# Attention weights turned by transposes after scaling, with the two maps added on VectorE, in place of 32-bit products

## The chip, the cores and the metric

One Trainium2 chip, the kernel as one program on 8 cores that don't talk to each other: each core computes 64 of the 512 latent tokens and writes its own slice. The time is device microseconds of the slowest core.

## The reference

One layer that feeds a differential attention branch and a gated linear recurrence from one normalised input (1024 wide, 512 latent tokens after 256 context tokens), gates and merges them. The part that the change touches is the attention weight of a head: two softmax maps of 64 queries by 768 keys, the second times a learned number, subtracted:

```python
s = jnp.einsum("bhmqd,bhmkd->bhmqk", qblk, k).astype(jnp.float32)
p = jax.nn.softmax(s, axis=-1)
w = p[:, :, 0] - lam * p[:, :, 1]
return jnp.einsum("bhqk,bhkd->bhqd", w.astype(v.dtype), v)
```

All inputs, weights and results are fp32.

## The kernel before

Every engine's program is written out by hand, with counting semaphores between them. PE multiplies fp32 data either as three products of rounded halves (`mm3`, high and low parts in a type that takes one pass, lines 445 to 447) or as a plain 32-bit product, which the trace shows as two instructions per tile.

The stage in question comes after the keys are made and the tokens of all six tiles are transposed (`hk`). Neither attention nor recurrence forms its values first: PE sums the normalised tokens with the weights of a head (`token_sums`, 18 matmuls of 512 columns per block of 128 channels) and multiplies those sums by the value weights later. The first loop runs d over 8 channel blocks for the recurrence (weights `ATh`, `ATl`), a second one over the same 8 blocks for the attention (weights `wTh`, `wTl`). The attention weights of head h are made during the first loop, which this text calls rounds 0 to 7:

- PE, round d: `scores(d)` (lines 739, 740) into PSUM banks 2, 3 or 4, 5; in round 6 sixteen one-column products that sum the gate values `gacc` over partitions (line 767, bank 7); `token_sums(d)`; `weights_T(d-1)` (line 748). The partitions of a score tile are 64 queries of the first map and 64 of the second. `weights_T` multiplies each of six 128x128 tiles of exponentials `E_` by a 128x64 matrix `cmat` that holds each row's coefficient twice over a selection, so one 32-bit product scales, subtracts the maps and turns the tile. It waits for `c_ready` (the matrix) and `wTl_ready` (head before read out of bank 6).
- VectorE, round d: the row maximum `softmax_max(d)` (line 1471), in rounds 0, 1, 3, 4 two instructions of the gate sums, `softmax_coef(d)` (reciprocal 1476, multiply 1477, `cmat` 1480), `wT_lo(d-1)` (line 1485), in rounds 0, 1, 3, 4 six more gate-sum instructions (lines 1237, 1238).
- ScalarE, round d: `softmax_exp(d)` (line 1094), `sum_copy(d)` (line 1104, PSUM to SBUF), `wT_hi(d-1)` (line 1110).
- After round 7: PE runs `scan_values(0)` (line 528, waits for `sum_copy(7)`), `weights_T(7)`, `scan_values(1)`, then the attention's token sums. VectorE and ScalarE each run their queue in order. SP only issues loads, in order, each behind the release of its buffer.

Of the kernel before, what the change touches and what calls it, by code (L numbers as in the profile page):

```python
# [15 lines left out]
F32 = mybir.dt.float32  # L16
F32R = mybir.dt.float32r
I32 = mybir.dt.int32
ALU = mybir.AluOpType
ACT = mybir.ActivationFunctionType  # L20
# [3 lines left out]
P = 128  # L24
D = 1024
KB = D // P
# [3 lines left out]
TOK = TL // CORES  # L30
NEAR = TL // 2 - TOK
FAR = TL // 2
TILES = T // P
HEADS = 8
# [36 lines left out]
FINISHED = ("hq", "q", "zH", "zA", "gA", "gH", "gv", "i", "wbh", "wo")  # L71
# [70 lines left out]
RAW, _turn = [], 0  # L142
# [29 lines left out]
def hybrid_layer(nc, a, out):  # L172
    with ExitStack() as ctx:
        def sem(name):
            return ctx.enter_context(nc.semaphore(name))

        top = [(nc.sbuf_base + 63) // 64 * 64]

        def place(name, shape, dt=F32, offset=None):
            size = 4  # L180
            for d in shape[1:]:
                size *= d
            if offset is None:
                offset = top[0]
                top[0] += (size + 31) // 32 * 32
            return nc.alloc_sbuf_tensor_at(name, shape, dt, offset=offset)
# [4 lines left out]
        wraw = [place(f"wraw{i}", [P, KB, UC]) for i in range(RING)]  # L191
        prod = place("prod", [P, 2, UC])
        qbd = place("qbd", [P, HEADS, P])
        hq = place("hq", [P, HO])
        hown = place("hown", [P, KB, 2, TOK], F32R)

        zg = {"zH": place("zH_out", [P, HO]), "zA": place("zA_out", [P, HO]), "gH": hq,
              "gA": small[:, SMALL["pairs"].start:SMALL["pairs"].start + HO]}
        ones = place("ones", [P, P])
        modT = place("modT", [P, 2 * KB, 2])  # L200
        gatev = place("gatev", [P, KB])
# [4 lines left out]
        epsv, lamv, gqs, gAs, lame = (vecs[:, 0:1], vecs[:, 1:2], vecs[:, 2:3], vecs[:, 3:4], vecs[:, 4:6])  # L206
# [4 lines left out]
        nmax = place("nmax", [P, HEADS])  # L211
        esum = place("esum", [P, HEADS])
        coef = place("coef", [P, HEADS])
        cmat = place("cmat", [P, 2, TOK])
        qdec = place("qdec", [P, 2, 2, TOK])
        qcum = place("qcum", [P, 2, TOK])

# [4 lines left out]
        wTh = place("wTh", [P, TILES, HO], F32R, offset=HT)  # L222
        wTl = place("wTl", [P, TILES, HO], F32R, offset=HT + 12288)
        sumH = place("sumH", [P, KB, HO], offset=HT + 24576)
        gacc = place("gacc", [P, 4, UC], offset=HT + 40960)
# [39 lines left out]
        yH = place("yH", [P, HO], offset=A0)  # L265
# [8 lines left out]
        E_ = place("E_", [P, 2, T], offset=top[0] - 6144)  # L274
# [13 lines left out]
        sq = place("sq", [P, HO], offset=KT + 16384)  # L288
# [10 lines left out]
        def two(i):  # L299
            return PS[:, i:i + 2, :].rearrange("p a b -> p (a b)")  # L300
# [30 lines left out]
        s_ready, max_ready, exp_ready, c_ready = sem("s_ready"), sem("max_ready"), sem("exp_ready"), sem("c_ready")  # L331
        wT_ready, wTh_ready = sem("wT_ready"), sem("wTh_ready")
        wTl_ready, zsig_ready = sem("wTl_ready"), sem("zsig_ready")
        gv_ready, o_copied = sem("gv_ready"), sem("o_copied")
        oss_ready, oroot_ready = sem("oss_ready"), sem("oroot_ready")
        y_ready, yh_ready, yl_ready = sem("y_ready"), sem("yh_ready"), sem("yl_ready")
# [104 lines left out]
        def _(pe):  # L441
# [77 lines left out]
            def scan_values(u):  # L519

                n = index("i", u)
                raw_wait(pe, n)
                if u == 0:
                    pe.wait_ge(own_free, FINISHED.index("i"))
                for cb in range(2):
                    o = slice((2 * u + cb) * TOK, (2 * u + cb + 1) * TOK)
                    for k in range(KB):
                        last = mm(ps[7][:, o], wraw[RAW[n]][:, k, cb * P:(cb + 1) * P], sumH[:, k, o],  # L528
                                  start=(k == 0), stop=(k == KB - 1))
                last.then_inc(plain_used, 1)  # L530

# [209 lines left out]

            def weights_T(h):

                pe.wait_ge(c_ready, h + 1)
                if h > 0:
                    pe.wait_ge(wTl_ready, h)
                for t in range(TILES):
                    last = mm(ps[6][:, t * TOK:(t + 1) * TOK], E_[:, h % 2, t * P:(t + 1) * P], cmat[:, h % 2, :],  # L748
                              start=True, stop=True)
                last.then_inc(wT_ready, 1)  # L750


# [5 lines left out]
            for d in range(KB):  # L758
                if d > 0:
                    scores(d)  # L760
                if d == 6:

                    pe.wait_ge(own_free, FINISHED.index("gv"))
                    pe.wait_ge(gacc_ready, 4)
                    for u in range(4):
                        for cb in range(2):
                            last = mm(ps[7][:, 2 * u + cb:2 * u + cb + 1], gacc[:, u, cb * P:(cb + 1) * P],
                                      ones[:, 0:1], start=True, stop=True)
                    last.then_inc(gv_ready, 1)
                token_sums(d, d, ATh, ATl)  # L770
                if d > 0:
                    weights_T(d - 1)

            def scan_norm():
                pe.wait_ge(o_copied, 1)
                mm(ps[2], ones[:], sq[:], start=True, stop=True).then_inc(oss_ready, 1)

            def attention_norm(i):
# [6 lines left out]
            def tail_product(what, u, k0=0, k1=KB):  # L785
# [18 lines left out]
                if k1 == KB:  # L804
                    last.then_inc(prod_ready, 1)

            pe.wait_ge(sum_copied, KB)
            scan_values(0)
            weights_T(HEADS - 1)
            scan_values(1)  # L810
            pe.wait_ge(wTh_ready, HEADS)
            pe.wait_ge(wTl_ready, HEADS)
# [58 lines left out]
        def _(act):  # L871
# [218 lines left out]
            def softmax_exp(h):  # L1090
                act.wait_ge(max_ready, h + 1)
                if h >= 2:
                    act.wait_ge(wT_ready, h - 1)
                link(f(E_[:, h % 2, :], two(2 + 2 * (h % 2))[:, 0:T], ACT.Exp, bias=nmax[:, h:h + 1],
                       accum_out=esum[:, h:h + 1]))
                act.sem_inc(exp_ready, 1)

            def sum_copy(n):
                act.wait_ge(sum_ready, n + 1)
                if n == KB:  # L1100

                    act.wait_ge(s_ready, HEADS)
                if n < KB:
                    f(sumH[:, n, :], ps[n % 2], ACT.Copy).then_inc(sum_copied, 1)
                else:
                    f(sumA[:, n - KB, :], ps[n % 2], ACT.Copy).then_inc(sum_copied, 1)

            def wT_hi(h):
                act.wait_ge(wT_ready, h + 1)
                f(wTh[:, :, h * TOK:(h + 1) * TOK], ps[6][:, 0:TILES * TOK].rearrange("p (t q) -> p t q", q=TOK),  # L1110
                  ACT.Copy).then_inc(wTh_ready, 1)

            for d in range(KB):
                softmax_exp(d)
                sum_copy(d)
                if d > 0:
                    wT_hi(d - 1)
            wT_hi(HEADS - 1)

            def scan_square():  # L1120

                act.wait_ge(plain_used, SCAN)
                f(sq[:], ps[7], ACT.Square).then_inc(o_copied, 1)

            def scan_root():
                act.wait_ge(oss_ready, 1)
# [74 lines left out]
        def _(dve):  # L1201
            link = Chain(dve, dve_chain)
            v = nc.vector
# [270 lines left out]
            def softmax_coef(h):  # L1474
                dve.wait_ge(exp_ready, h + 1)
                link(v.reciprocal(coef[:, h:h + 1], esum[:, h:h + 1]))
                link(v.tensor_tensor(coef[:, h:h + 1], coef[:, h:h + 1], lamv[:], ALU.mult))
                if h >= 2:
                    dve.wait_ge(wT_ready, h - 1)
                v.tensor_scalar(cmat[:, h % 2, :], c["sel"], coef[:, h:h + 1], None, ALU.mult).then_inc(c_ready, 1)  # L1480

            def wT_lo(h):
                dve.wait_ge(wTh_ready, h + 1)
                o = slice(h * TOK, (h + 1) * TOK)
                v.tensor_tensor(wTl[:, :, o], ps[6][:, 0:TILES * TOK].rearrange("p (t q) -> p t q", q=TOK),
                                wTh[:, :, o].bitcast(F32), ALU.subtract).then_inc(wTl_ready, 1)

            def gate_sums(us, ks):

# [11 lines left out]
            for d in range(KB):  # L1501
                softmax_max(d)
                if d in gate_parts:
                    us, k = gate_parts[d]
                    gate_sums(us, range(k, k + 1))
                softmax_coef(d)
                if d > 0:
                    wT_lo(d - 1)
                if d in gate_parts:
                    gate_sums(us, range(k + 1, k + 4))  # L1510
                elif d == 6:
                    dve.wait_ge(gv_ready, 1)
                    v.tensor_tensor(gatev[:], ps[7][:, 0:KB], c["bm"][:, 2 * KB:3 * KB], ALU.add).then_inc(own_free, 1)
            wT_lo(HEADS - 1)

            def scan_branch():
                dve.wait_ge(oroot_ready, 1)
                link(v.reciprocal(root[:], root[:]))
                link(v.scalar_tensor_tensor(yH[:], ps[7], c["gH"], root[:], ALU.mult, ALU.mult))
                dve.sem_inc(own_free, 1)  # L1520
                v.tensor_tensor(yH[:], yH[:], zg["zH"][:], ALU.mult).then_inc(y_ready, 1)

# [275 lines left out]
```

## Time and profile before

| | us |
|---|---|
| median of 3 runs | 535.26 |
| lowest, highest | 516.62, 537.02 |
| profiled execution | 521.09 |
| its span on the slowest core (core 4) | 519.4 |
| spans of the eight cores | 511.1 to 519.4 |

Busy in the span: PE 480.4 us (92%), DVE 314.7 (61%), ACT 226.3 (44%), POOL 70.0 (13%). A row of a timeline gives the start in us from the start of the span, the duration, the engine, the line, what is written and read, how many instructions were merged into the row, and in brackets how long the engine had been idle before it and what released it. In the chain of work a row is a piece of the path that ended last, so its duration is what it adds to the path, overlap taken off. PEclk is the clock granted to TensorE, 1.00 for 2.4 GHz and 0.50 for 1.2 GHz.

### The profile page before, as it was taken

To read this page: it belongs to the slowest core of one execution; us is meant where nothing else is said; L and a number is where in the kernel's file an instruction comes from. 1 tells how busy PE (TensorE), PEld (TensorE's weight loads), DVE (VectorE), ACT (ScalarE), POOL (GpSimd) and SP (SyncE) were. 2 spreads that over 40 slices of the span, in tenths; PEclk is the share of its full clock that TensorE was granted. 3 is DMA by queue.
4 is the path that set the end of the run, shared out by engine and by line. 5 is a ranking of instruction groups with operands and counts; after the bars stand their busy time and mean duration, and the time that the engine had idled before them with its cause. 6 is when DMAs were issued, how large, how long until landed. Compare 5 with 4: busy or idle time off the path is not lost.

```text
span 519.4 us, 8878 instructions; the slowest of 8 cores (511.1 to 519.4 us)
## 1 busy us (share of the span) xinstructions
PE 480.4 (92%) x3266; PEld 432.1 (83%) x3266; DVE 314.7 (61%) x487; ACT 226.3 (44%) x326; POOL 70.0 (13%) x80
## 2 busy tenths in 40 slices
PE   0986789799999999999999999998999999998897
PEld 0964579698998898989989999996888988797897
DVE  1678796857667798788295747475563201526751
ACT  4685755632543544434263635264323102435420
POOL 0100110000000000000569751432000000000000
PEclk9997999799999999999999999999999999999977
DMA  8997157443454434456222222200404284447900
GB/s 242 326 329 256 64 203 259 148 161 123 134 191 144 141 123 163 162 186 220 82 81 85 82 83 88 76 1 1 161 3 163 68 276 157 167 163 266 281 23 21
DMA packets 12746, 76.62 MB, mean 148 GB/s; under 512 B 1376, under 2 KB 1952, under 8 KB 5024
## 3 DMA queue, kind: packets, MB, share of 16 engines
q1 hardware_dynamic: 12704, 76.05, 43.1%
q8 instruction: 27, 0.44, 0.4%
q14 instruction: 15, 0.12, 0.1%
HBM read 75.79 MB, written 0.26 MB: 146 GB/s over the span
## 4 chain that ended last, share of the span: by engine, by line
PE 79%; DVE 6%; ACT 5%; issue 4%; DMA 3%; POOL 1%; POOLq 1%; ACTq 0%; DVEq 0%; SPq 0%
PE PS L445 15%; PE PS L446 15%; PE PS L447 15%; PE PS L460 4%; PE PS L461 4%; PE PS L607 3%; PE PS L528 3%; DVE wsplit L1213 3%; ACT wsplit L889 2%; PE PS L512 2%; DMA wraw_scan<-w_units 2%; PE PS L748 2%; PE PS L830 2%; PE PS L597 2%; PE PS L596 2%
## 5 line engine op out<-in xcount | busy, mean ns | idle before, releaser
L1213 DVE TENSOR_TENSOR wsplit<-wraw,wsplit 128x2048 fp32r<-128x2048 f32 (+1 forms) x52 | 103.6, 2000 | 37.6 <-ACT wsplit L889 36.1
L889 ACT ACTIVATE wsplit<-wraw 128x2048 fp32r<-128x2048 f32 (+1 forms) x52 | 85.8, 1651 | 9.2 <-DMA wraw<-w_units 9.2
L445 PE MATMUL PS<-hT,wsplit 128*128 128x512 f32 (+1 forms) x192 | 70.8, 369 | 2.3 <-DVE hT L1256 2.0
L447 PE MATMUL PS<-hT,wsplit 128*128 128x512 f32 (+1 forms) x192 | 69.0, 359 | 0.0
L446 PE MATMUL PS<-hT,wsplit 128*128 128x512 f32 (+1 forms) x192 | 69.0, 359 | 0.0
L445 PE MATMUL PS<-wsplit,hT 128*128 128x256 f32 x192 | 55.3, 288 | 0.0
L447 PE MATMUL PS<-wsplit,hT 128*128 128x256 f32 x192 | 54.3, 283 | 0.0
L446 PE MATMUL PS<-wsplit,hT 128*128 128x256 f32 x192 | 54.3, 283 | 0.0
L460 PE MATMUL PS<-wsplit,hown 128*128 128x256 f32 x192 | 47.1, 285 | 1.6 <-POOL hown L1613 1.6
L461 PE MATMUL PS<-wsplit,hown 128*128 128x256 f32 x192 | 46.1, 280 | 0.0
L445 PEld LDWEIGHTS PS<-hT,wsplit 128*128 128x128 f32 x192 | 37.0, 193 | 8.7 <-issue 3.7
L446 PEld LDWEIGHTS PS<-hT,wsplit 128*128 128x128 f32 x192 | 37.0, 193 | 5.4 <-issue 0.5
L447 PEld LDWEIGHTS PS<-hT,wsplit 128*128 128x128 f32 x192 | 36.9, 192 | 5.4
L460 PEld LDWEIGHTS PS<-wsplit,hown 128*128 128x128 f32 x192 | 36.2, 188 | 2.4 <-issue 2.0
L445 PEld LDWEIGHTS PS<-wsplit,hT 128*128 128x128 f32 x192 | 36.8, 191 | 0.3
L446 PEld LDWEIGHTS PS<-wsplit,hT 128*128 128x128 f32 x192 | 36.8, 192 | 0.0
L447 PEld LDWEIGHTS PS<-wsplit,hT 128*128 128x128 f32 x192 | 36.8, 192 | 0.0
L461 PEld LDWEIGHTS PS<-wsplit,hown 128*128 128x128 f32 x192 | 36.1, 188 | 0.2
L1031 ACT ACTIVATE raw<-PS 128x512 f32<-128x512 f32 x12 | 7.2, 599 | 50.7 <-PE PS L447 37.2
L902 ACT ACTIVATE prod<-PS 128x256 f32<-128x256 f32 (+1 forms) x42 | 15.8, 378 | 30.2 <-PE PS L803 17.3
L1390 DVE TENSOR_REDUCE ssn<-raw 128x8 f32<-128x512 f32 x12 | 8.2, 686 | 32.4 <-ACT raw L1032 32.4
L607 PE MATMUL PS<-rms_diag,xt 128*128 128x128 f32 x96 | 14.5, 316 | 13.1 <-DVE rms_diag L1263 12.8
(249 smaller groups left out, 1014.9 us busy)
## 6 DMA issues: line engine op xcount, KB each, us to landing
wraw<-w_units SPq DMA_DIRECT2D x49, 1024.0 KB, 6.0
wraw_scan<-w_units SPq DMA_DIRECT2D x6, 1024.0 KB, 5.4
wraw<-w_f SPq DMA_DIRECT2D x8, 512.0 KB, 3.5
wraw<-w_b SPq DMA_DIRECT2D x8, 512.0 KB, 3.5
xt<-tokens SPq DMA_DIRECT2D x3, 1024.0 KB, 12.0
wraw_more<-w_units SPq DMA_DIRECT2D x3, 1024.0 KB, 7.1
wraw_tail<-w_units SPq DMA_DIRECT2D x2, 1024.0 KB, 9.1
small<-small SPq DMA_DIRECT2D x1, 705.5 KB, 5.4
```

The costliest lines, as they stand in the source:

```text
L445: mm(dst, xh, yh, start=first, stop=False)
L446: mm(dst, xh, yl, start=False, stop=False)
L447: return mm(dst, xl, yh, start=False, stop=last)
L460: mm(dst, both(k), split_buffer(m)[:, 0, k, :], start=(k == 0), stop=False)
L461: last = mm(dst, both(k), split_buffer(m)[:, 1, k, :], start=False, stop=(k == KB - 1))
L512: last = mm(dst[:, j * TOK:(j + 1) * TOK], prod[:, o % 2, cb * P:(cb + 1) * P], c["sel"], start=True, stop=True)
L528: last = mm(ps[7][:, o], wraw[RAW[n]][:, k, cb * P:(cb + 1) * P], sumH[:, k, o], start=(k == 0), stop=(k == KB - 1))
L596: mm(dst, kf[:, s, f_at[t]], qdec[:, s, 0, :], start=True, stop=False)
L607: last = mm(two(b)[:, k * P:(k + 1) * P], xt[:, t, k * P:(k + 1) * P], rms_diag[:, t, :], start=True, stop=True)
L889: f(split_buffer(m)[:, 0, :, 0:w], raw_unit(n), ACT.Copy).then_inc(hi_ready, 1)
L902: f(prod[rows, o % 2, :], ps[3 + o % 2][rows, 0:UC], ACT.Copy).then_inc(prod_copied, 1)
L1213: v.tensor_tensor(s[:, 1, :, 0:w], raw_unit(n), s[:, 0, :, 0:w].bitcast(F32), ALU.subtract).then_inc(lo_ready, 1)
```

## The change

`weights_T` no longer multiplies. ScalarE scales the exponentials in place by the row's coefficient (`scale_exp`, after `softmax_exp`, before `sum_copy`); PE turns the six tiles with transposes into banks 6 and 7 (768 columns, the two maps side by side); ScalarE copies the second map's half out of PSUM (`wT_side`), VectorE adds the first map's half from PSUM to it (`wT_sum`, result in SBUF), and only then `wT_hi` and `wT_lo` follow, now from SBUF. `weights_T(h)` waits for the scaled exponentials of head h and the sum of head h-1. `cmat` goes. As bank 7 is taken, `scan_values` goes to bank 3, and the gate values to bank 2 and behind `weights_T(7)`; the wait on `own_free` moves from `scan_values` to `scan_norm`. `wsum` and `wside` lie over `hown`, which is dead by then.

```diff
+        wsum = place("wsum", [P, TILES, TOK], offset=HOWN)
+        wside = place("wside", [P, TILES, TOK], offset=HOWN + 1536)
...
                 raw_wait(pe, n)
-                if u == 0:
-                    pe.wait_ge(own_free, FINISHED.index("i"))
-                        last = mm(ps[7][:, o], wraw[RAW[n]][:, k, cb * P:(cb + 1) * P], sumH[:, k, o],
+                        last = mm(ps[3][:, o], wraw[RAW[n]][:, k, cb * P:(cb + 1) * P], sumH[:, k, o],
             def weights_T(h):
-                pe.wait_ge(c_ready, h + 1)
+                pe.wait_ge(scaled_ready, h + 1)
                 if h > 0:
-                    pe.wait_ge(wTl_ready, h)
+                    pe.wait_ge(wsum_ready, h)
                 for t in range(TILES):
-                    last = mm(ps[6][:, t * TOK:(t + 1) * TOK], E_[:, h % 2, t * P:(t + 1) * P], cmat[:, h % 2, :],
-                              start=True, stop=True)
+                    last = nc.tensor.transpose(two(6)[:, t * P:(t + 1) * P], E_[:, h % 2, t * P:(t + 1) * P], ident)
                 last.then_inc(wT_ready, 1)
             def scan_norm():
                 pe.wait_ge(o_copied, 1)
+                pe.wait_ge(own_free, FINISHED.index("i"))
+            def gate_values():
+                pe.wait_ge(exp_ready, HEADS - 1)
+                pe.wait_ge(gacc_ready, 4)
+                for u in range(4):
+                    for cb in range(2):
+                        last = mm(ps[2][:, 2 * u + cb:2 * u + cb + 1], gacc[:, u, cb * P:(cb + 1) * P],
+                                  ones[:, 0:1], start=True, stop=True)
+                last.then_inc(gv_ready, 1)
             scan_values(0)
             weights_T(HEADS - 1)
+            gate_values()
             scan_values(1)
...
+            def scale_exp(h):
+                act.wait_ge(c_ready, h + 1)
+                f(E_[:, h % 2, :], E_[:, h % 2, :], ACT.Copy, scale=coef[:, h:h + 1]).then_inc(scaled_ready, 1)
+            def wT_side(h):
+                act.wait_ge(wT_ready, h + 1)
+                if h > 0:
+                    act.wait_ge(wsum_ready, h)
+                maps_T = two(6)[:, 0:TILES * P].rearrange("p (t m q) -> p t m q", m=2, q=TOK)
+                f(wside[:], maps_T[:, :, 1, :], ACT.Copy).then_inc(side_ready, 1)
             def wT_hi(h):
-                act.wait_ge(wT_ready, h + 1)
-                f(wTh[:, :, h * TOK:(h + 1) * TOK], ps[6][:, 0:TILES * TOK].rearrange("p (t q) -> p t q", q=TOK),
-                  ACT.Copy).then_inc(wTh_ready, 1)
+                wT_side(h)
+                act.wait_ge(wsum_ready, h + 1)
+                f(wTh[:, :, h * TOK:(h + 1) * TOK], wsum[:], ACT.Copy).then_inc(wTh_ready, 1)
             for d in range(KB):
                 softmax_exp(d)
+                scale_exp(d)
                 sum_copy(d)
                 if d > 0:
                     wT_hi(d - 1)
...
-                link(v.tensor_tensor(coef[:, h:h + 1], coef[:, h:h + 1], lamv[:], ALU.mult))
-                if h >= 2:
-                    dve.wait_ge(wT_ready, h - 1)
-                v.tensor_scalar(cmat[:, h % 2, :], c["sel"], coef[:, h:h + 1], None, ALU.mult).then_inc(c_ready, 1)
+                v.tensor_tensor(coef[:, h:h + 1], coef[:, h:h + 1], lamv[:], ALU.mult).then_inc(c_ready, 1)
+            def wT_sum(h):
+                dve.wait_ge(side_ready, h + 1)
+                if h > 0:
+                    dve.wait_ge(wTl_ready, h)
+                maps_T = two(6)[:, 0:TILES * P].rearrange("p (t m q) -> p t m q", m=2, q=TOK)
+                v.tensor_tensor(wsum[:], maps_T[:, :, 0, :], wside[:], ALU.add).then_inc(wsum_ready, 1)
             def wT_lo(h):
-                v.tensor_tensor(wTl[:, :, o], ps[6][:, 0:TILES * TOK].rearrange("p (t q) -> p t q", q=TOK),
-                                wTh[:, :, o].bitcast(F32), ALU.subtract).then_inc(wTl_ready, 1)
+                v.tensor_tensor(wTl[:, :, o], wsum[:], wTh[:, :, o].bitcast(F32), ALU.subtract).then_inc(wTl_ready, 1)
                 softmax_coef(d)
                 if d > 0:
+                    wT_sum(d - 1)
                     wT_lo(d - 1)
```

## Rows read from the trace of the kernel before

**Rows 1.** The page: the chain that ended last, share of the span by engine.

```profile
PE 79%; DVE 6%; ACT 5%; issue 4%; DMA 3%; POOL 1%; POOLq 1%; ACTq 0%; DVEq 0%; SPq 0%
```

**Rows 2.** The chain in order of time, round 5 to 6: start us, us, what.

```profile
386.12 0.91 PE PS L739 x2
387.03 0.43 PE PS L740 x2
387.46 0.23 PE PS L445
...
391.62 1.28 PE PS L748 x12
...
394.25 1.68 PE PS L767 x16
```

**Rows 3.** Timeline of DVE, round 2 (columns as told above).

```profile
370.01 0.95 DVE L1471 TENSOR_REDUCE nmax<-PS 128x1 f32<-128x768 f32 x1
372.29 0.16 DVE L1476 RECIPROCAL coef<-esum 128x1 f32<-128x1 f32 x1 [1.33 <-ACTq L1096]
372.56 0.16 DVE L1477 TENSOR_TENSOR coef<-coef,vecs 128x1 f32<-128x1 f32 x1
...
373.40 0.56 DVE L1485 TENSOR_TENSOR wTl<-PS,wTh 128x384 fp32r<-128x384 f32 x1 [0.25 <-ACT wTh L1110]
373.98 0.96 DVE L1471 TENSOR_REDUCE nmax<-PS 128x1 f32<-128x768 f32 x1
```

**Rows 4.** Timeline of ACT, round 2.

```profile
371.11 0.90 ACT L1094 ACTIVATE E__113<-PS,nmax 128x768 f32<-128x768 f32 x1 [4.79 <-DVE nmax L1471]
...
372.32 0.60 ACT L1104 ACTIVATE sumH<-PS 128x512 f32<-128x512 f32 x1 [0.21 <-ACT E__113 L1094]
372.81 0.48 ACT L1110 ACTIVATE wTh<-PS 128x384 fp32r<-128x384 f32 x1
```

**Rows 5.** Timeline of DVE, rounds 3 to 5 (those with gate sums).

```profile
380.01 0.56 DVE L1485 TENSOR_TENSOR wTl<-PS,wTh 128x384 fp32r<-128x384 f32 x1 [2.89 <-ACT wTh L1110]
...
383.50 0.96 DVE L1471 TENSOR_REDUCE nmax<-PS 128x1 f32<-128x768 f32 x1 [0.17 <-DVE gacc L1238]
...
390.12 0.95 DVE L1471 TENSOR_REDUCE nmax<-PS 128x1 f32<-128x768 f32 x1
```

**Rows 6.** The chain in order of time: transposes of the token tiles before the stage.

```profile
339.98 5.25 PE PS L721 x48
```

**Rows 7.** Groups of instructions: busy us, mean ns | idle before.

```profile
L1088 ACT ACTIVATE ATh<-AT 128x1024 fp32r<-128x1024 f32 x3 | 3.2, 1051 | 0.0
```

**Rows 8.** Timeline, start and end of the stage.

```profile
364.29 1.45 PE L748 MATMUL PS<-cmat,E__113 128*128 128x64 f32 x12
...
366.43 0.56 DVE L1485 TENSOR_TENSOR wTl<-PS,wTh 128x384 fp32r<-128x384 f32 x1 [1.97 <-ACT wTh L1110]
...
408.12 3.74 PE L528 MATMUL PS<-sumH,wraw 128*128 128x64 f32 x32
```

**Rows 9.** Core 0: a PE row of the timeline, then windows (busy us, PE first).

```profile
481.46 1.19 PE L782 MATMUL PS<-sq,ones 128*128 128x256 f32 x2 [5.30 <-ACT sq L1137]
...
482.00:484.00 2.00, 2.00 (x10) 1.89 (x9) 1.02 (x3) 0.80 (x2) 0.00 (x0) 0.50 0.98 319
...
488.00:490.00 2.00, 2.00 (x19) 2.00 (x19) 2.00 (x2) 0.24 (x1) 0.00 (x0) 1.00 0.80 328
```

**Rows 10.** Core 7: the same.

```profile
480.71 1.03 PE L782 MATMUL PS<-sq,ones 128*128 128x256 f32 x2 [4.28 <-ACT sq L1137]
...
481.00:484.00 3.00, 3.00 (x14) 2.83 (x14) 1.91 (x4) 1.18 (x4) 0.00 (x0) 0.50 0.99 330
```

**Rows 11.** Core 4: the same.

```profile
480.63 0.67 PE L782 MATMUL PS<-sq,ones 128*128 128x256 f32 x2 [2.70 <-ACT sq L1137]
...
481.00:485.00 4.00, 4.00 (x35) 3.97 (x34) 2.91 (x4) 2.86 (x4) 0.00 (x0) 1.00 1.01 326
```

**Rows 12.** Spans and granted clock of the cores.

```profile
core 1: 516.5 us, clock 0.977
```

More of the change, by code:

```diff
@@ L194, in hybrid_layer @@
         hq = place("hq", [P, HO])
+        HOWN = top[0]
         hown = place("hown", [P, KB, 2, TOK], F32R)
+        wsum = place("wsum", [P, TILES, TOK], offset=HOWN)
+        wside = place("wside", [P, TILES, TOK], offset=HOWN + 1536)
         zg = {"zH": place("zH_out", [P, HO]), "zA": place("zA_out", [P, HO]), "gH": hq,
@@ L213, in hybrid_layer @@
         coef = place("coef", [P, HEADS])
-        cmat = place("cmat", [P, 2, TOK])
         qdec = place("qdec", [P, 2, 2, TOK])
@@ L333, in hybrid_layer @@
         wTl_ready, zsig_ready = sem("wTl_ready"), sem("zsig_ready")
+        scaled_ready, wsum_ready, side_ready = sem("scaled_ready"), sem("wsum_ready"), sem("side_ready")
         gv_ready, o_copied = sem("gv_ready"), sem("o_copied")
@@ L760, in _ @@
                     scores(d)
[L761 to L769, printed above, removed]
                 token_sums(d, d, ATh, ATl)
@@ L1122, in scan_square @@
                 act.wait_ge(plain_used, SCAN)
-                f(sq[:], ps[7], ACT.Square).then_inc(o_copied, 1)
+                f(sq[:], ps[3], ACT.Square).then_inc(o_copied, 1)
             def scan_root():
@@ L1510, in _ @@
                     gate_sums(us, range(k + 1, k + 4))
-                elif d == 6:
-                    dve.wait_ge(gv_ready, 1)
-                    v.tensor_tensor(gatev[:], ps[7][:, 0:KB], c["bm"][:, 2 * KB:3 * KB], ALU.add).then_inc(own_free, 1)
+            wT_sum(HEADS - 1)
             wT_lo(HEADS - 1)
+            dve.wait_ge(gv_ready, 1)
+            v.tensor_tensor(gatev[:], ps[2][:, 0:KB], c["bm"][:, 2 * KB:3 * KB], ALU.add).then_inc(own_free, 1)
             def scan_branch():
@@ L1518, in scan_branch @@
                 link(v.reciprocal(root[:], root[:]))
-                link(v.scalar_tensor_tensor(yH[:], ps[7], c["gH"], root[:], ALU.mult, ALU.mult))
+                link(v.scalar_tensor_tensor(yH[:], ps[3], c["gH"], root[:], ALU.mult, ALU.mult))
                 dve.sem_inc(own_free, 1)
```

## The prediction

> **What bounds the kernel now.** I read the page's chain first: TensorE (PE) carries most of the path [rows 1]. The edit lies in the stage from about 352 to 417 us, so I read its chain piece by piece. For eight heads d, PE runs `scores(d)`, `token_sums(d)`, `weights_T(d-1)` with no wait between: scores 0.91 + 0.43 = 1.34 us, token sums from 387.46 to 391.62 = 4.16 us, the twelve 32-bit products of `weights_T` 1.28 us, in all 6.78 us a round; the sixteen one-column products of the gate values cost another 1.68 us in round 6 [rows 2]. So PE sets this stage. What counts next is how much slack the other two engines have. Their work is one loop through both: maximum (VectorE), exponential (ScalarE), coefficient (VectorE), `sum_copy` and `wT_hi` (ScalarE), `wT_lo` (VectorE), next maximum. The DVE and ACT rows of round 2 show that loop with no wait on PE: from the maximum at 370.01 to the next at 373.98, 3.97 us [rows 3, 4]. Where the gate sums stand between `wT_lo` and the next maximum it is longer: 380.01 to 383.50 = 3.49 us for that part in round 3, and 383.50 to 390.12 = 6.62 us for the whole of round 4 [rows 5]. Against PE's 6.78 the second loop has 2.8 us of slack in a plain round, 0.16 us in round 4 and none in round 3 (`wT_lo` comes 3.39 us behind the maximum there at the earliest, as worked out below, and 3.39 + 3.49 = 6.88). That slack is what the change spends.
>
> **The change part by part.**
>
> PE: twelve products a head become six transposes. This form is in the trace: 48 transposes of 128x128 in 5.25 us, 0.109 us each [rows 6], so 6 x 0.109 = 0.66 us instead of 1.28: 0.62 less a head, 5.0 over eight. The gate values move from round 6 to behind `weights_T(7)`; 1.68 us either way. There the chain hi and lo of head 7 runs beside them and `scan_values(1)`; with that cover gone nothing changes on PE. `scan_values` only changes its bank; the wait on `own_free` moves to `scan_norm`, whose release is long there.
>
> The second loop, in a plain round, counted from the start M of the maximum. Before: reciprocal at +2.28, multiply at +2.55 for 0.16, so the coefficient is there at +2.71 [rows 3]; `sum_copy` at +2.31, `wT_hi` 0.49 later, `wT_lo` 0.59 after that, at +3.39 (0.48 of work and 0.11 of handing over), the next maximum 0.58 on [rows 3, 4]. After: the small product `cmat` goes. ScalarE must wait for the coefficient: VectorE hands over in 0.15 us (370.01 + 0.95 to 371.11), so the scaling starts at +2.86. Its price isn't in the trace; the exponential of the same 128x768 takes 0.90 [rows 4], a copy of 128x1024 from SBUF 1.05 [rows 7]; I take 0.93, near the first, and 0.10 of overlap with the next instruction as `sum_copy` has it (0.60 long, next after 0.49). `sum_copy` at +3.69, the side copy at +4.18 (0.49 long, the price of `wT_hi`), VectorE's sum at +4.78 (0.56, the price of `wT_lo`, also PSUM and SBUF), `wT_hi` at +5.49 (0.50: it now reads SBUF; ends 0.48 and 1.05), `wT_lo` at +6.10 (0.56 as before), the next maximum at **+6.68**. That is 2.71 us more than 3.97, and more than PE's new round of 1.34 + 4.16 + 0.66 = 6.16. Half of it (1.38) is the scaling in front of `sum_copy`, half the side copy and the sum. Queued behind ScalarE's new wait for the coefficient is `sum_copy(d)`, which PE needs only for `token_sums(d+2)`, a round later; queued behind VectorE's wait for the side copy is the whole rest of its round.
>
> The rounds with gate sums: round 3 takes 6.10 + 3.49 = 9.59, round 4 6.62 + 2.71 = 9.33.
>
> Where it starts: `weights_T(0)` still starts at 364.29 [rows 8]; its six transposes take 0.66 and are seen some 0.25 later, at 365.2; ScalarE's scaling and `sum_copy` of head 1 end about 365.4, so side copy, sum, hi put `wT_lo(0)` at 367.3 against 366.43, and the maximum of round 2 at 370.9 instead of 370.01. Then the maxima come at 377.6 (round 3), 387.2, 396.5, 403.2 and 409.9 (round 7). `sum_copy(7)` starts 3.69 later, at 413.6, and ends at 414.2; `scan_values(0)` waits for it and starts at 414.3. Before, it started at 408.12, right behind `weights_T(6)` [rows 8]. So the stage is **6.2 us late** at that point, in spite of PE's savings.
>
> What PE shows meanwhile: `weights_T(h)` now waits for the sum of head h-1, at +5.34 of a round. PE alone would reach it at 382.8, 389.0, then 398.8, 408.1; the sums are there at 382.9, 392.5, 401.9, 408.6. Waits of 3.5 and 3.1 us in front of `weights_T(4)` and (5), and 5.0 us in front of `scan_values(0)`.
>
> Behind it: `weights_T(7)` 0.6 less, the gate values 1.7 more (they left round 6). At the first attention sum the shift is 6.2 - 0.6 + 1.7 = **7.3 us**. The side chain of head 7 takes 2.6 us beside 5.3 us of PE work, so it's hidden. SP's loads behind it wait for PE's own progress (`plain_used`, `sum_ready`), so the tail moves as a whole. The gate weights' last loads follow the gate sums, under 1 us later in the first half, and what they load is used no earlier than that.
>
> The clock. Where PE had sat idle for 5.30 us (core 0) its granted clock was 0.50 afterwards, the lower of its two levels (1.2 of 2.4 GHz), and 2 us held 10 matmuls instead of the 19 at 1.00 [rows 9]; after 4.28 us (core 7) it was 0.50 too [rows 10]; after 2.70 us (core 4) it stayed at 1.00 [rows 11]. The 5.0 us wait in front of `scan_values(0)` is like the first two. Core 0's clock is back at 1.00 some 6.5 us after that wait ended [rows 9], so at most about 3 us are lost there; core 7 has 3 us at 0.50 [rows 10], 1.5 lost. I take **2.0 us** on the path (ends 0 and 3).
>
> The waits of 3.5 and 3.1 lie between the rows. If the clock falls there too, PE loses up to 3.0 us of a block that has 3.1 to spare before the second loop releases it: nothing to add, 1 us at most. The Trainium skill (TensorE: Matmul & The Clock Gate, "HAM oscillation") says that a loop which waits on something else each round falls to half rate each round and pays each time; it speaks against this change. By that rule all three waits cost, and the time would be 1 to 2 us above mine; this case's trace agrees for the waits of 4.28 and 5.30 us and not for the one of 2.70.
>
> **Sum.** 7.3 + 2.0 = 9.3 us on the profiled execution of 521.1 us (span 519.4): 530.4, so **530 us**. The median of the runs shown is 535.3, above the profiled one, and the fastest 516.6; a run like the median would be at 544.6, one like the fastest at 523.9 without the clock's term. And the cores differ: the one next to the slowest had 516.5 [rows 12].
>
> **The rivals.**
>
> 1. The second loop binds and the clock falls before `scan_values(0)`: +9.3, 530 us. Chance 0.50. For it: rounds 3 and 4 have next to no slack [rows 5].
> 2. It binds, the clock holds: +7.3, 528 us, 0.20. It decides by whether the last wait stays under some 3 us.
> 3. PE stays the bound (the other side): the new ScalarE and VectorE steps fit in the old idle time. For it: ScalarE sat idle 4.79 us before an exponential [rows 4]. Against it: that idle time is the wait for the loop's other half. It needs a plain round of 6.16 or less and the two gated rounds made up, 6.2 us less over the loop: then 5.0 us of transposes come off, less 0.3 because `sum_copy(7)` still gates `scan_values(0)`: 516 us. Chance 0.08.
> 4. The loop is dearer than that: the ends of the unknown prices (scaling 1.05, hi 0.7) and 0.1 more at each new handing over make 0.65 us a round, over six rounds 4 us: 534 us; with the clock down after each wait 536. Chance 0.15.
> 5. The loop as summed, and the clock down after all three waits, with a block of 5.5 us beside each held at 0.50 for longer than its 3.1 us of cover: 1 to 2 us more, 532 us. Chance 0.05. This is what the page on the clock gate, named above, would have.
> 6. Anything else 0.02.
>
> **How the numbers follow.** The range runs from 524 (loop alone, fastest run) to 545 (full sum, median run); it leaves out rival 3 and little else. About 2% is what a measurement of this kernel tells from no change: 10.4 us, that is 531.5. Rivals 4 and 5 and a third of rival 1 lie above it: slower 0.37. A gain of 10 us isn't to be had, as PE saves 5.0: faster 0.02. Within 2%: 0.61.
>
> **What the profile after would show.** `weights_T` as 48 transposes of about 0.11 us; PE waits of about 3 us before two of them with VectorE's sum as releaser, and 5 us before `scan_values(0)` on `sum_copy`; maxima 6.7 us apart in plain rounds and 9.3 to 9.6 in the gated ones; the first attention sum about 7 us later (or 9 with the clock at 0.50 behind the wait). I'm wrong if PE shows no wait there, or if maxima stay under 6.2 us apart.

## The result and the profile after

| | before | after |
|---|---|---|
| median, us | 526.71 (4 runs) | 533.22 (4 runs) |
| lowest, highest | 516.62, 537.02 | 531.98, 534.38 |
| profiled execution | 521.09 | 533.04 |
| spans of the eight cores | 511.1 to 519.4 | 526.9 to 531.5 |

The ratio is 1.0305, with a 95% interval of 1.0258 to 1.0353: the change makes the kernel 3% slower, on 517 us about 16 us. Some executions of a program on eight cores are disturbed on one die (cores 0 to 3 or 4 to 7): ratios leave those out, so this one is larger than that of the medians in the table, and of kernels that were disturbed on cores 0 to 3 in every execution this text gives no ratio and reads cores 4 to 7.

From the page of the kernel after, in the same columns as the page of before:

```profile
span 531.5 us, 8822 instructions; the slowest of 8 cores (526.9 to 531.5 us)
...
PE 483.6 (91%) x3218; PEld 432.6 (81%) x3218; DVE 317.2 (60%) x487; ACT 236.7 (45%) x342; POOL 70.0 (13%) x80
...
PEclk9997999799999999999999999999997569999899
...
PE 70%; DVE 9%; ACT 9%; issue 6%; DMA 4%; POOL 1%; ACTq 0%; DVEq 0%; SPq 0%; POOLq 0%
```

PE is busy 3.2 us longer with 48 instructions fewer, which fits a lower clock, not more work: the PEclk line has a "756" at slices 31 to 33, 399 to 438 us. And the chain leaves PE: 70% of it where there was 79% [rows 1], with VectorE and ScalarE at 9% each. Both answer to a step of the prediction.

The loop first. Timeline of the slowest core (core 3): rounds 3, 4, 5 and 6 by VectorE's maxima, then one plain round piece by piece on VectorE and ScalarE, then what PE waited for.

```profile
377.34 0.95 DVE L1485 TENSOR_REDUCE nmax<-PS 128x1 f32<-128x768 f32 x1
...
386.89 0.96 DVE L1485 TENSOR_REDUCE nmax<-PS 128x1 f32<-128x768 f32 x1 [0.17 <-DVE gacc L1252]
...
396.20 0.95 DVE L1485 TENSOR_REDUCE nmax<-PS 128x1 f32<-128x768 f32 x1
...
402.73 0.95 DVE L1485 TENSOR_REDUCE nmax<-PS 128x1 f32<-128x768 f32 x1
405.02 0.16 DVE L1490 RECIPROCAL coef<-esum 128x1 f32<-128x1 f32 x1 [1.33 <-ACTq L1098]
405.29 0.16 DVE L1491 TENSOR_TENSOR coef<-coef,vecs 128x1 f32<-128x1 f32 x1
407.51 0.56 DVE L1498 TENSOR_TENSOR wsum<-PS,wside 128x384 f32<-128x384 f32 x1 [2.07 <-ACT wside L1119]
408.80 0.56 DVE L1503 TENSOR_TENSOR wTl<-wsum,wTh 128x384 fp32r<-128x384 f32 x1 [0.72 <-ACT wTh L1124]
409.27 0.95 DVE L1485 TENSOR_REDUCE nmax<-PS 128x1 f32<-128x768 f32 x1
...
405.54 0.94 ACT L1112 ACTIVATE E__114<-E__114,coef 128x768 f32<-128x768 f32 x1 [0.71 <-DVE coef L1491]
406.39 0.58 ACT L1106 ACTIVATE sumH<-PS 128x512 f32<-128x512 f32 x1
406.86 0.48 ACT L1119 ACTIVATE wside<-PS 128x384 f32<-128x384 f32 x1
408.17 0.53 ACT L1124 ACTIVATE wTh<-wsum 128x384 fp32r<-128x384 f32 x1 [0.82 <-DVE wsum L1498]
...
392.38 0.85 PE L749 MATMUL PS<-small,E__114 128*128 128x128 f32 x6 [3.00 <-DVE wsum L1498]
...
401.68 1.51 PE L749 MATMUL PS<-small,E__114 128*128 128x128 f32 x6 [2.97 <-DVE wsum L1498]
...
413.75 6.41 PE L529 MATMUL PS<-sumH,wraw 128*128 128x64 f32 x32 [2.26 <-ACT sumH L1106]
```

A plain round takes 409.27 - 402.73 = 6.54 us where it took 3.97 [rows 3]; round 3 takes 9.55 and round 4 9.31. The side copy and the sum stand in VectorE's queue between the multiply and `wTl`, and the whole rest of the round stands behind them. PE now waits twice for the sum, 3.00 and 2.97 us, and once for `sum_copy(7)`.

Then the end of the stage, in the chain of work of core 3 (start, us it adds to the path, engine, line; L529 is `scan_values`, L749 the six transposes, L804 the gate values, L448 to L450 the attention's token sums):

```profile
413.75 6.41 PE PS L529 x32
420.16 1.28 PE PS L749 x6
421.44 3.20 PE PS L804 x16
424.64 6.93 PE PS L529 x32
431.57 0.53 PE PS L448
...
435.32 0.23 PE PS L448
```

and the same stretch in windows (us, busy time of PE, PEld, DVE, ACT and POOL, then PEclk, DMA share, GB/s):

```profile
412.00:414.00 2.00, 0.25 (x3) 0.28 (x3) 0.00 (x0) 1.80 (x3) 0.00 (x0) 1.00 0.00 0
414.00:416.00 2.00, 2.00 (x14) 2.00 (x13) 1.12 (x2) 0.52 (x1) 0.00 (x0) 0.61 0.00 0
416.00:418.00 2.00, 2.00 (x11) 2.00 (x11) 0.00 (x0) 0.00 (x0) 0.00 (x0) 0.50 0.00 0
...
432.00:434.00 2.00, 2.00 (x6) 1.56 (x5) 0.00 (x0) 0.00 (x0) 0.00 (x0) 0.50 0.90 328
434.00:436.00 2.00, 2.00 (x8) 1.58 (x7) 0.00 (x0) 0.00 (x0) 0.00 (x0) 0.77 1.04 319
436.00:438.00 2.00, 2.00 (x11) 1.63 (x10) 0.00 (x0) 0.45 (x1) 0.00 (x0) 1.00 0.47 180
```

This is where most of the time went. Every PE piece behind the wait takes nearly twice its price at full clock: `scan_values(0)` 6.41 us (3.74 as a row of before, [rows 8]), six transposes 1.28 (0.66 at 0.109 each), the gate values 3.20 (1.68, [rows 2]), `scan_values(1)` 6.93. The granted clock is 0.50 from 416 to 434, through all of the narrow work and into the token sums, whose pieces cost 0.43 us and fall to 0.23 about 3.7 us after the first of them. All eight cores show it: their waits in front of `scan_values(0)` are 2.2 to 4.7 us, and the mean clock of the stretch behind them is 0.50 to 0.53.

To see where 16 us lie I cut each core's path at three instructions that every kernel here has: the first of `scores(0)`, of `scan_values(0)`, and of the attention's token sums, and the end of those sums. In us; the range is over the cores:

| stretch | before | after | added, mean of 8 cores |
|---|---|---|---|
| A: `scores(0)` to `scan_values(0)` | 55.5 | 60.7 | 5.1 |
| B: to the first attention sum | 8.5 | 17.4 to 18.2 | 9.2 |
| C: to the end of these sums | 41.0 | 42.6 to 43.5 | 1.9 |

The sum is 16.2 us. In B the edit itself adds 1.0 (gate values 1.7 more, transposes 0.6 less), so 8.2 us of it are the clock, and all of C's 1.9: **about 10 us for the clock, 6 for the edit**. The time behind C, up to PE's last instruction, isn't longer than before (51.6 to 55.3 us against 51.7 to 58.8); on the mean it is 2.3 us shorter, so in these two traces the spans grew by 14.1 us and not by 16.2.

### The profile page after: what moved, and what is told of

It is laid out like the page before. It is cut to its first block, busy times and chain, and to the rows that moved or that the text cites. A ratio compares the mean times of both kernels' runs of the same rounds, so it can differ in the third digit from the quotient of the medians.

```text
span 531.5 us, 8822 instructions; the slowest of 8 cores (526.9 to 531.5 us)
## 1 busy us (share of the span) xinstructions
PE 483.6 (91%) x3218; PEld 432.6 (81%) x3218; DVE 317.2 (60%) x487; ACT 236.7 (45%) x342; POOL 70.0 (13%) x80
## 4 chain that ended last, share of the span: by engine, by line
PE 70%; DVE 9%; ACT 9%; issue 6%; DMA 4%; POOL 1%; ACTq 0%; DVEq 0%; SPq 0%; POOLq 0%
PE PS L448 13%; PE PS L449 12%; PE PS L450 12%; PE PS L463 4%; PE PS L464 4%; PE PS L529 4%; PE PS L608 3%; DVE wsplit L1227 2%; PE PS L515 2%; ACT wsplit L891 2%; PE PS L598 2%; DVE gacc L1252 2%; DMA wraw<-w_units 2%; PE PS L597 2%; PE PS L794 2%
## 5 line engine op out<-in xcount | busy, mean ns | idle before, releaser
L448 PE MATMUL PS<-hT,wsplit 128*128 128x512 f32 (+1 forms) x192 | 70.9, 369 | 2.4 <-DVE hT L1270 2.1
L450 PE MATMUL PS<-hT,wsplit 128*128 128x512 f32 (+1 forms) x192 | 69.0, 359 | 0.0
L448 PE MATMUL PS<-wsplit,hT 128*128 128x256 f32 x192 | 55.3, 288 | 0.0
L450 PE MATMUL PS<-wsplit,hT 128*128 128x256 f32 x192 | 54.3, 283 | 0.0
L448 PEld LDWEIGHTS PS<-hT,wsplit 128*128 128x128 f32 x192 | 37.0, 193 | 8.8 <-issue 3.9
L450 PEld LDWEIGHTS PS<-hT,wsplit 128*128 128x128 f32 x192 | 36.9, 192 | 5.4
L448 PEld LDWEIGHTS PS<-wsplit,hT 128*128 128x128 f32 x192 | 36.8, 191 | 0.3
L450 PEld LDWEIGHTS PS<-wsplit,hT 128*128 128x128 f32 x192 | 36.8, 192 | 0.0
```

The source lines that it names most:

```text
L448: mm(dst, xh, yh, start=first, stop=False)
L450: return mm(dst, xl, yh, start=False, stop=last)
```

## The experiments

Theory: the loop is 5 us longer, and the wait in front of `scan_values(0)` puts the clock down over narrow work, which costs more than the wait. Rival: the clock has another cause in the change (transposes in place of products, the gate values in their new place), or the clock matters little and the time lies elsewhere. Chips differed between the series (medians of before 532.5, 535.0, 518.5), so each ratio is against before on its own chip. "Filler" means wide products (512 columns, inputs long in SBUF, at L811 of the kernels that have them) into a bank that is free then; nobody reads their result. No experiment leaves anything of the computation out.

**1. A filler in the wait** (18 products).

```diff
+            def filler(n):
+                pe.wait_ge(exp_ready, HEADS - 1)
+                for i in range(n):
+                    mm(ps[2], hk[:, 0, 0, i % TILES, :], ATh[:, i % TILES, :], start=True, stop=True)
+            filler(18)
             pe.wait_ge(sum_copied, KB)
             scan_values(0)
```

> The changed kernel with 18 idle-time matmuls of 512 columns (token tiles by scan weights, 4.2 us at full clock, into the free bank 2, read by nobody) on PE in front of the wait for sum_copy(7); nothing else is changed. Theory (clock): PE's wait in front of scan_values(0) drops its clock to 0.50, and the narrow products behind it stay there until the wide token sums run; with the wait filled the clock stays at 1.00, scan_values(0) takes 3.6 us instead of 6.4, the stretch from scan_values(0) to the first attention sum 9.6 us instead of 17.5, and the time falls by 9 to 10 us to about 524 although PE does more. Rival (loop only: the loss is the loop's delay and a later tail, the clock follows from it): scan_values(0) starts at the same place and the time stays at 533.

Ratio 1.0165 (1.0087 to 1.0244) instead of 1.0305: about half of the 9 to 10 us that I had expected. Stretch A stays at 60.6 to 61.1; B is 9.5 to 13.0 instead of 17.4 to 18.2. Core 4, windows:

```profile
432.00:434.00 2.00, 2.00 (x20) 2.00 (x20) 0.88 (x3) 0.52 (x1) 0.00 (x0) 1.00 0.59 221
434.00:436.00 2.00, 2.00 (x13) 2.00 (x12) 0.00 (x0) 0.00 (x0) 0.00 (x0) 0.55 1.03 299
```

The wait is filled (nothing is left of it on three cores, 0.6 to 0.7 us on five), `scan_values(0)` runs at 1.00 on all eight, but on core 4 the clock still falls at 434, over seven us into the narrow work and with no wait near it: 32-bit products, six transposes, sixteen one-column products and 32-bit products in a row. On seven cores it falls so, 5.8 to 7.8 us in. On core 5 it holds, and there B is 9.5, C 41.0: the price of the edit in B without the clock is measured with that, 9.5 - 8.5 = 1.0 us. So the wait is one trigger, and a long narrow stretch can be another. Experiment 4 takes the gate values out of it.

**2. The wait without the change**: before, with nine ScalarE copies in front of `sum_copy(7)`.

```diff
                 softmax_exp(d)
+                if d == KB - 1:
...
+                    act.wait_ge(sum_ready, KB)
+                    for _ in range(9):
+                        link(f(sq[:, 0:512], E_[:, 0, 0:512], ACT.Copy))
                 sum_copy(d)
```

> The kernel before, with nine extra copies of 128x512 on ScalarE between its release by the last scan token sum and sum_copy(7) (some 6 to 7 us), so that PE waits some 6 us in front of scan_values(0); none of the changed loop is in it. Clock theory: the stretch from scan_values(0) to the first attention sum grows from 8.5 us to about 15 and the whole costs 6 + 6 + 2, some 14 to 16 us more than before. Rival (loop only): the wait alone, 6 us.

**The same with a filler** (24 products) in the wait.

> The same as b1_wait, with 24 matmuls of 512 columns (5.5 us at full clock, read by nobody) on PE inside that wait. Clock theory: the clock stays at 1.00, only the wait remains, 6 to 7 us more than before, and this kernel is 8 to 9 us faster than b1_wait. Rival: the same time as b1_wait.

1.0243 (1.0181 to 1.0305) and 1.0065 (1.0031 to 1.0099), that is 13 and 3.5 us on 532.5 where I had expected 14 to 16 and 6 to 7. PE timeline of core 4, first without the filler:

```profile
424.47 7.06 PE L528 MATMUL PS<-sumH,wraw 128*128 128x64 f32 x32 [6.32 <-ACT sumH L1104]
431.32 2.77 PE L748 MATMUL PS<-cmat,E__113 128*128 128x64 f32 x12
433.88 7.04 PE L528 MATMUL PS<-sumH,wraw 128*128 128x64 f32 x32
```

then with it:

```profile
421.62 3.76 PE L528 MATMUL PS<-sumH,wraw 128*128 128x64 f32 x32 [0.81 <-ACT sumH L1110]
425.21 1.50 PE L748 MATMUL PS<-cmat,E__113 128*128 128x64 f32 x12
426.55 3.74 PE L528 MATMUL PS<-sumH,wraw 128*128 128x64 f32 x32
```

Both have the same late `sum_copy(7)` (stretch A 62.0 and 62.1). Behind it B is 16.2 against 8.5 and C about 42.7 against 41.0, on all eight cores. So the clock is worth 9.5 us by the two ratios (1.78% of 532.5), 9.4 by the stretches, in a kernel that has none of the change. The transposes are not needed for it. That the delay itself (6.5 us in A) shows as only 3.5 us in the time of the second kernel (0.65% of 532.5) isn't explained for certain. In the traces the stretch from the end of C to PE's last instruction is 52.7 us on the mean of its cores, against 55.4 in the trace of before, which was taken in another series; three cores of before lose the clock for 13.7 us there (shown below), and none of this kernel's does for more than 6.9.

**3. The gate values in the wait**, in front of `scan_values(0)`.

```diff
+            gate_values()
             pe.wait_ge(sum_copied, KB)
             scan_values(0)
             weights_T(HEADS - 1)
-            gate_values()
```

> The changed kernel with gate_values() moved from behind weights_T(7) into the wait in front of scan_values(0). Clock theory: the sixteen one-column products (3.2 us at half clock) leave the path; that is -3.2 us, to 530. If one-column products are enough to keep the clock at 1.00 over the wait, the rest comes as in a1_filler, about 522. Rival (loop only): -1.7 us, their price at full clock, 531.5.

1.0244 (1.0167 to 1.0321), an interval that holds the 1.0305 of the change too; the gain shows in B, 13.6 to 14.8. The one-column products fill 1.7 us of the wait and leave B, which at 0.50 is worth 3.2 us; the clock falls all the same, and `scan_values(0)` takes 7.06 us in the chain of core 4. But PE still sat idle for 1.8 to 3.0 us behind them. So 1.7 us of one-column products in front of such a wait did not keep the clock; whether they would if they filled it wholly isn't shown.

**4. Gate values and filler in the wait**: experiment 3 and 14 wide products behind the gate values. It ran twice, and only the second series gives a ratio.

> The changed kernel with the gate values in the wait in front of scan_values(0) and 14 wide matmuls (512 columns, read by nobody, 3.2 us) behind them in the same wait. In a1_filler the clock held over the wait but fell some 7 us later, in the narrow work, at the earliest behind the transposes and one-column products. Clock theory: with the one-column products out of that stretch and the clock at 1.00 at its start, the stretch from scan_values(0) to the first attention sum takes 7.9 us as worked out from 3.57 + 0.66 + 3.57, and the time is 1.0 to 1.3% above the kernel before (the loop's 5.1 us and the work left), against 1.65% in a1_filler. Rival (narrow work alone lets the clock fall, wherever the one-column products are): 10 to 13 us and 1.6% as in a1_filler.

> The kernel of c1_gates_filler again, for its ratio. Theory: the loop's delay is left (5.1 us to scan_values(0), 0.8 us less behind it), ratio 1.007 to 1.012, against 1.03 of the change. Rival (the delay also costs in the tail's loads): 1.015 and more.

The second: 1.0110 (1.0062 to 1.0159), inside the 1.007 to 1.012 that I had expected. PE timeline of core 4:

```profile
407.45 3.45 PE L811 MATMUL PS<-ATh,hk 128*128 128x512 f32 x14
410.74 3.68 PE L529 MATMUL PS<-sumH,wraw 128*128 128x64 f32 x32
414.26 0.82 PE L749 MATMUL PS<-small,E__114 128*128 128x128 f32 x6
414.92 3.68 PE L529 MATMUL PS<-sumH,wraw 128*128 128x64 f32 x32
```

B is 7.7 and C 41.0 on all eight cores of both series: the clock's 10 us are gone, and with the gate values in the wait B is even shorter than before. What is left of the change is A: 60.8 on four cores, 61.7 on one and 63.3 on three. On these four the clock had fallen behind the second 3-us wait and the token sums ran at 0.50 for 3.4 to 6.8 us; gate values and filler ran at 1.00 again (3.44 us for the 14 products on core 5), but began so late that they ended behind `sum_copy(7)`. The mean of A is 61.9, and 61.9 + 7.7 + 41.0 is 5.5 us more than before's 105.0, 1.1% of 518.5, as measured; on the four cores whose filler fits (A within 0.2 us of the change's) it is 4.5 us. This is the loop's price, less the 0.8 us that the gate values save in B.

**5. The scaling on VectorE**, to see whether the loop's length is what sets A.

```diff
-                scale_exp(d)
...
+                link(v.tensor_tensor(coef[:, h:h + 1], coef[:, h:h + 1], lamv[:], ALU.mult))
+                v.tensor_scalar(E_[:, h % 2, :], E_[:, h % 2, :], coef[:, h:h + 1], None, ALU.mult).then_inc(scaled_ready, 1)
```

> The changed kernel with the scaling of the exponentials on VectorE (behind the coefficient) instead of ScalarE; everything else as in the change. Loop theory: sum_copy no longer stands behind the coefficient, a plain round falls from 6.54 to about 5.3 us, under PE's 6.2; the waits in front of weights_T(4) and (5) go or stay under 1 us, the one in front of scan_values(0) falls to about 2 us, and from scores(0) to scan_values(0) it takes 52 to 53 us instead of 60.7 (before: 55.5). If clock and loop are all that was wrong, the time is 0 to 1% above the kernel before (the gate values still stand in the narrow stretch). Rival (VectorE is the dearer place, its queue being the longer one): the round stays above 6.2 and the time near that of the change, +3%.

No ratio; cores 4 to 7 (spans 516.2 to 520.6) are read. The slowest of these four has a median of 520.7 us over the executions, against 515.2 for before on the same chip: 1.1% slower, where I had expected 0 to 1%. VectorE and PE timeline of core 4:

```profile
394.44 0.95 DVE L1480 TENSOR_REDUCE nmax<-PS 128x1 f32<-128x768 f32 x1
...
397.26 0.62 DVE L1487 TENSOR_SCALAR E__114<-E__114,coef 128x768 f32<-128x768 f32 x1
...
399.65 0.95 DVE L1480 TENSOR_REDUCE nmax<-PS 128x1 f32<-128x768 f32 x1
...
402.80 6.57 PE L529 MATMUL PS<-sumH,wraw 128*128 128x64 f32 x32 [2.43 <-ACT sumH L1106]
```

The scaling takes 0.62 us in place of 0.94, and it also drops two handings over and moves out from in front of `sum_copy` and the side copy: the round is 5.21 us, shorter than PE's own 6.16, and A is 52.8, 2.7 less than before. The Trainium skill (ScalarE: Activation LUTs, "Rules for kernel authors") would have a plain multiply on VectorE and not on ScalarE; the two rows agree. But PE, which now waits for nothing but 0.9 us and the last 2.4, still finds the clock at 0.50 behind those 2.4 us, and B is 16.5 to 17.7. So 7.9 us of the loop are gone and nearly all of the clock's price is still paid.

**6. Towards a version that beats both.** Scaling and multiply in one VectorE instruction with two scalar operands, and the gate values behind the first of the attention's token sums (the first kernel below), or the gate values in the wait (the second):

```diff
+                v.tensor_scalar(E_[:, h % 2, :], E_[:, h % 2, :], coef[:, h:h + 1], lamv[:, 0:1], ALU.mult,
+                                ALU.mult).then_inc(scaled_ready, 1)
...
                 token_sums(d, KB + d, wTh, wTl)
+                if d == 0:
+                    gate_values()
```

> a3_scale_dve with the coefficient's multiply folded into the scaling (two scalar operands, one instruction) and the gate values behind the first attention token sums, out of the narrow stretch. Loop and clock theory: scan_values(0) 52 us behind scores(0), 7.9 us from there to the first attention sum, gate values 1.7 us, no stretch at 0.50 before the tail: 2 to 3 us faster than the kernel before, ratio 0.995. Rival (narrow work alone lets the clock fall): 0 to 3 us slower than before.

> The same with the gate values in the wait in front of scan_values(0), where they fill about 2 us. Loop theory: 1.7 us less than best1, ratio 0.992. Rival (one-column products in a row with the narrow ones let the clock fall): the clock falls before the attention sums and it is slower than best1.

Neither gives a ratio; the slowest of cores 4 to 7 has a median of 520.7 and 518.2 us against before's 515.2, so both are slower than before, where I had expected them faster. On these cores A is 52.8 and B 13.0 to 14.3 and 12.9 to 14.5, where I had expected 7.9 for the first: a miss. A wait of 2.45 us and, in the second, one of 0.78 behind sixteen one-column products were enough, with narrow work behind them. The fused multiply gained nothing either: the instruction takes 0.68 us, and the sum then waits 0.23 for the side copy.

The first of the two with ten wide products in the wait:

> best1 with 10 wide matmuls (512 columns, 2.3 us, read by nobody) in the wait of 2.4 us in front of scan_values(0). In best1 the clock fell some 3 us behind that wait. Clock theory (wait and narrow work add up): with the wait filled the clock holds as in c1_gates_filler, from scan_values(0) to the first attention sum 7.7 us instead of 13 to 14, and the kernel is 4 to 6 us faster than best1 and 1 to 3 us faster than the kernel before (ratio about 0.995). Rival (the narrow work alone is enough): the stretch stays at 12 us or more.

0.9951 (0.9925 to 0.9977), B 7.75 on all cores. Then the second half of the gate sums spread over rounds 3 to 6 instead of 3 and 4, without a filler, and with one of six products:

```diff
+            gate_parts = {0: ((0, 1), 0, 4), 1: ((0, 1), 4, 4), 3: ((2, 3), 0, 2), 4: ((2, 3), 2, 2), 5: ((2, 3), 4, 2),
+                          6: ((2, 3), 6, 2)}
```

> best1 with the second half of the gate sums spread over rounds 3 to 6 (four instructions each instead of eight in rounds 3 and 4), no wide filler. Loop theory: the four rounds take 6.2 us each, no faster than PE, so PE hardly waits in front of scan_values(0) (under 1 us) and gets there 51 us behind scores(0). Clock: if the wait is what matters, the stretch behind takes 7.7 us and the ratio is 0.99; if narrow work with transposes in it is enough by itself, it takes 11 to 14 us.

> best5 with 6 wide matmuls (1.4 us, read by nobody) in front of scan_values(0). Clock theory: 1 us later at scan_values(0) than best5, the clock holds, 7.7 us behind it, ratio 0.99 to 0.995. Rival (narrow work alone): the stretch as in best5 without the wide ones, above 11 us.

Without the filler 0.9974 (0.9943 to 1.0006). A is 50.9 as expected, but the wait, expected under 1 us, is 1.68 us on core 0 and core 4 alike, with the same work on both sides of it. B is 7.75 on five cores and 12.4 to 12.7 on cores 4, 5 and 6. Windows, core 0 and then core 4, each from 0.5 to 1 us into `scan_values(0)`:

```profile
406.00:408.00 2.00, 2.00 (x20) 2.00 (x20) 0.56 (x1) 0.48 (x1) 0.00 (x0) 1.00 0.87 344
408.00:410.00 2.00, 2.00 (x21) 2.00 (x20) 0.00 (x0) 0.43 (x1) 0.00 (x0) 1.00 0.90 377
```

```profile
402.00:404.00 2.00, 2.00 (x20) 2.00 (x20) 0.94 (x2) 0.52 (x1) 0.00 (x0) 1.00 1.02 430
404.00:406.00 2.00, 2.00 (x13) 2.00 (x13) 0.00 (x0) 0.00 (x0) 0.00 (x0) 0.55 0.35 147
```

With six fillers it is 0.9939 (0.9908 to 0.9970), 515.23 us against 518.51, B 7.75 on all eight cores:

```profile
400.03 1.65 PE L811 MATMUL PS<-ATh,hk 128*128 128x512 f32 x6
401.94 3.76 PE L529 MATMUL PS<-sumH,wraw 128*128 128x64 f32 x32 [0.26 <-ACT sumH L1113]
```

That is the fastest kernel of the study, by a little: the intervals of the last three overlap, so what the six fillers bring shows in B on three cores and not clearly in the time. It beats before and the change, before by more than the interval allows for chance, though by under 1%: 50.95 + 7.75 + 42.8 = 101.5 us, 3.5 less than before's 105.0 (its C holds the gate values), 0.7% of 518.5, and 0.6% was measured.

## Why the prediction was right or wrong

I had put 530 us, +1.8% on the profiled execution, with "within 2%" likeliest. Measured is +3.05%: slower by more than 2%. The time lies in the range; the outcome given the most chance did not come. That 530 is so near to 533 is luck in part: the change added about 16 us and not 9.3, but onto the 517 us that the ratio rests on and not onto the profiled 521.

- **PE's saving** held. Six transposes add 0.66 us where PE runs at 1.00, as 0.109 each would have it.
- **The second loop as the new bound** held: 6.54 us a plain round for 6.68, round 3 9.55 for 9.59, round 4 9.31 for 9.33. The prices of the unseen pieces were near: scaling 0.94 (0.93), side copy 0.48 (0.49), sum 0.56, hi 0.53 (0.50). Most of the 0.14 us a round lies at its end: the next maximum starts 0.47 us behind `wTl` (408.80 to 409.27), where I took the 0.58 of [rows 3]. The two new handings over from VectorE to ScalarE, 0.09 and 0.10 us and not 0.15, are made up by the later start of the sum (0.65 us behind the side copy's, not 0.60). Rival 3, PE staying the bound, and rival 4, a dearer loop, are out: the sign of rival 3, maxima under 6.2 us apart, is missing, and the loop is cheaper than summed.
- **`scan_values(0)` 6.2 us late** was 5.1. Counted from `scores(0)`, the maximum of round 2 came 0.6 us earlier than I had it, and plain rounds of 6.54 take off 0.4 more.
- **The waits**: 3.5, 3.1 and 5.0 predicted; core 3 has 3.00, 2.97 and 2.26, core 4 2.97, 1.29, 0.22 and 4.67. The last is shorter on core 3 because the clock fell with its second 3-us wait (it is 0.50 from 400.9 to 407.7) and stretched the token sums into the time that PE would have waited. That this costs nothing was said.
- **The clock, the step that failed.** "I take 2.0 us on the path (ends 0 and 3)". It is about 10: 8.2 in B and 1.9 in C. That the clock would fall was right; its price was read from the wrong place. In [rows 9, 10] 256-column products follow the wait, and the clock is back at 1.00 some 3 to 6.5 us later. Here 18 us of 64-column 32-bit products, transposes and one-column products follow, and the clock stays at 0.50 until wide token sums run. The end of 3 us was no bound: it assumed that the recovery doesn't depend on what runs. The trace of before would have told otherwise, on its slowest core and farther on in the tail (core 4; two groups of sixteen 64-column products, one at either clock, the row between them, and a window):

```profile
495.93 1.95 PE L830 MATMUL PS<-mT,wraw 128*128 128x64 f32 x16
498.86 0.63 PE L502 MATMUL PS<-small,prod 128*128 128x64 f32 x4 [0.99 <-ACT prod L902]
...
500.96 3.62 PE L830 MATMUL PS<-mT,wraw 128*128 128x64 f32 x16
...
501.00:503.00 2.00, 2.00 (x11) 2.00 (x11) 2.00 (x2) 0.00 (x0) 0.00 (x0) 0.50 0.00 0
```

  Behind a wait of 0.99 us come 10 us of narrow work and then 256-column products, and the clock stays at 0.50 from 499.4 to 513.1, 13.7 us. Cores 1 and 6 show the same, and these three have the longest time behind C (58.4 to 58.8 us, the others 51.7 to 54.4). Had the price been bounded from above by the work that stands behind the wait, all of it at half clock, the end would have been the new B's own length, 8.5 + 1.0 = 9.5 us; 7.3 + 9.5 on 521 is 538, and "slower" would have had most of the chance.
- **The Trainium skill's rule** (TensorE: Matmul & The Clock Gate, "HAM oscillation") that a burst after each wait starts at half rate and pays each time was weighed and priced at 1 to 2 us. The trace agrees that 3-us waits can do it: on each core the clock fell at one of the two (on cores 4 and 7 the first, on the others the second). Those falls cost nothing here, A being 60.6 to 60.7 on all cores, as the cover that the prediction gave them holds. What decided was one fall with long narrow work behind it.

Shown: that the wait with narrow work behind it costs about 10 us with or without the change (experiment 2), that filling it takes these away when nothing else is changed (2), and in the changed kernel when the gate values leave the narrow stretch as well (4; the filler alone brings about half, 1), that the loop's length sets A (5), and what is left of the change when the clock holds (5.5 us on the mean, 4.5 where the filler fits). Not settled: why with equal waits and equal work the clock fell on three cores of eight, and in experiment 1 on seven; whether it is the one-column products or the length of the narrow stretch that matters there; whether the old 32-bit `weights_T` in this place would hold the clock better than transposes; scaling on GpSimd was not tried.

## What to carry to other kernels

A wait on PE is to be priced by the work behind it: where wide products follow, half clock ends in a few us; where long narrow work follows, count that whole stretch twice. When work is moved off PE onto engines with slack, walk the other engines' loop with all its queued steps and put the multiply where it needs no handing over. Wide products without a reader, put in such a wait and short enough to end within it, cost nothing on the path (A of the best kernel is the same with and without) and were worth 1.8% where one long fall was sure (experiment 2) and 0.3%, within the noise, where it came on three cores (best kernel). Where they ended behind the wait they cost up to 2.5 us (experiment 4).

## What was not expected of the hardware

- The clock fell without a wait next to it: in experiment 1 PE of core 4 was busy 2.00 of each 2.00 us and the clock went from 1.00 to 0.55, 7.7 us into 32-bit 64-column products, transposes and one-column products; on core 5 the same work ran at 1.00. In experiment 4 the same stretch without the one-column products, 7.7 us, ran at 1.00.
- Waits as short as 1.68 us (three of eight cores) and 0.78 us behind one-column products ended at 0.50 when narrow work followed; a wait of 3.00 us on core 3 with 512-column work behind it left 1.00, though on core 4 the same wait ended at 0.50. [rows 11], 2.70 us at 1.00, had 256-column work behind it.
- After the fall in front of or in `scan_values(0)` the clock came back 3.5 to 5.3 us after the first 512-column token sum, 3.7 us on core 3.
